# The S5 recurrence runs as jobs inside the slots of the SSD stage

### What is the reference?

```python
x = x + 0.5 * swiglu(rmsnorm(x, ffn1_norm), ...)
u, z, xbc, dt_raw = split(rmsnorm(x, mix_norm) @ w_in)   # S5 u: 512 channels
# S5: 32 channel groups x 16 channels, each drives 64 complex diagonal states
bu = einsum('blgh,gph->lbgp', u, bbar)                   # re and im
x_ = associative_scan(x[t] = abar * x[t-1] + bu[t])      # re and im
y  = Re(C x_) + d_skip * u
v  = gelu(y);  o5 = v * sigmoid(v @ s5_w_glu + s5_b_glu)
# SSD (Mamba-2): causal conv of width 4, 24 heads x 64, 4 groups, chunks of 128,
#   D skip, silu(z) gate and grouped RMSNorm -> o_ssd
x = x + concat(o5, o_ssd) @ w_out
x = x + 0.5 * swiglu(rmsnorm(x, ffn2_norm), ...);  y = rmsnorm(x, final_norm)
```

### What does the change do?

The S5 stage and the barrier behind it are gone. Each of the 16 row groups has an input job "sbu" in slot 3 + 7i/2 and two output jobs "sy" three or four slots later; the scan and the phase products stand in the slots between. U, the block inputs' weights and the phase table of one row group at a time are loaded from DRAM; the phase tables are made by GpSimd during the first FFN, before by VectorE after the projection. The GLU is twenty jobs in slots 66 to 69. The SSD's outputs of groups 0 to 2 are stored to DRAM and loaded again at slot 62. The small matmuls that make the S5 tables stand between the projection's matmuls, and the dt stores moved from GpSimd's queue to SyncE's. The core of the diff:

```diff
+    def s5_in(i):
+        return 3 + 7 * i // 2
+
+    def s5_out(i):
+        return s5_in(i) + (3 if i % 2 else 4)
+
...
+        for i_ in range(16):
+            if K_ == s5_out(i_):
+                add_jobs((K_, 3), ("sy", 0, 0, i_), ("sy", 0, 1, i_))
+            if K_ == s5_in(i_):
+                add_jobs((K_, 3), ("sbu", 0, 0, i_))
+        if K_ >= 66 and K_ < 70:
+            n0_, n1_ = ((0, 4), (4, 8), (8, 14), (14, 20))[K_ - 66]
+            add_jobs((K_, 3), *[("glu", 0, n_ // 4, n_ % 4) for n_ in range(n0_, n1_)])
...
+    def load_u_sp(i):
+        if i >= 2:
+            sp.wait_ge(sem("v_out"), 32 * (i - 1))
+            wait_full(sp, "sy", 0, 1, i - 2)
+        for q in range(2):
+            g = 2 * i + q
+            sp.dma_start(out=U[i % 2][:, q, :], in_=u_scr[16 * g:16 * g + 16].rearrange("c j b -> j c b")).then_inc(sem("ul%d" % (i % 2)), 16)
+        sp.dma_start(out=Bq[i % 2], in_=b_scr[:, i]).then_inc(sem("bl%d" % (i % 2)), 16)
+
+    def load_e_sp(i):
+        if i:
+            sp.wait_ge(sem("rem"), i)
+        sp.dma_start(out=E, in_=e_scr[:, i]).then_inc(sem("el"), 16)
+
+    def store_v_sp(i):
+        sp.wait_ge(sem("gelu"), i + 1)
+        for q in range(2):
+            sp.dma_start(out=v_scr[:, 2 * i + q], in_=U[i % 2][:, q, 0:272]).then_inc(sem("v_out"), 16)
+
...
+    def s5_slot_sp(K):
+        for i in range(16):
+            if K == s5_out(i) + 2:
+                store_v_sp(i)
+        for i in range(1, 16):
+            if K == s5_in(i) - 1 and i >= 2:
+                load_u_sp(i)
+            if K == s5_in(i):
+                load_e_sp(i)
...
+        if K == 62:
+            sp.wait_ge(sem("st_s5"), 48)
+            sp.wait_ge(sem("v_out"), 512)
+            sp.wait_ge(sem("omst"), 192)
+            for t in range(4):
+                sp.dma_start(out=om[t][:, 0:9, :], in_=om_scr[:, t]).then_inc(sem("omin%d" % t), 16)
+        if K == 64:
+            wait_full(sp, "z", 3, 4, 2)
+            for kt in range(4):
+                sp.dma_start(out=vch[:, kt], in_=v_scr[:, 8 * kt:8 * kt + 8, :, 0:256].rearrange("j g c b -> (g c) j b")).then_inc(sem("v_in"), 16)
+                sp.dma_start(out=vsm[:, kt], in_=v_scr[0:4, 8 * kt:8 * kt + 8, :, 256:272].rearrange("j g c b -> (g c) j b")).then_inc(sem("v_in"), 16)
+
...
+    def s5_slot_pool(K):
+        for i in range(16):
+            if K == s5_in(i) + 1:
+                wait_evac(pool, "sbu", 0, 0, i)
+                pool.tensor_tensor(out=T1[:, 0], in0=T1[:, 0], in1=T2[:, 1], op=ALU.add)
+                pool.tensor_tensor(out=T1[:, 1], in0=T1[:, 1], in1=T2[:, 0], op=ALU.subtract).then_inc(sem("wv"), 1)
+            if K == s5_in(i) + 3:
+                pool.wait_ge(sem("rem"), i + 1)
+                if i:
+                    wait_full(pool, "sy", 0, 1, i - 1)
+                pool.tensor_tensor(out=plast[:, 0, i:i + 1], in0=T1[:, 0, 255:256], in1=T3[:, 1, 255:256], op=ALU.subtract)
+                pool.tensor_tensor(out=plast[:, 1, i:i + 1], in0=T1[:, 1, 255:256], in1=T3[:, 0, 255:256], op=ALU.add)
+                pool.tensor_tensor(out=hist[:, 0, 1:256], in0=T1[:, 0, 0:255], in1=T3[:, 1, 0:255], op=ALU.subtract)
+                pool.tensor_tensor(out=hist[:, 1, 1:256], in0=T1[:, 1, 0:255], in1=T3[:, 0, 0:255], op=ALU.add).then_inc(sem("hist"), 1)
+
...
+        elif kind == "sbu":
+            pe.wait_ge(sem("ul%d" % (m % 2)), 32 * (m // 2 + 1))
+            pe.wait_ge(sem("bl%d" % (m % 2)), 16 * (m // 2 + 1))
+            for c in range(2):
+                for q in range(2):
+                    mm = pe.matmul(bank[64 * q:64 * q + 64, 256 * c:256 * c + 256], Bq[m % 2][:, c, 64 * q:64 * q + 64], U[m % 2][:, q, 0:256], start=True, stop=True)
+        elif kind == "sy":
+            q, gg = tt, 2 * m + tt
+            if m == 0 and q == 0:
+                pe.wait_ge(sem("tz"), 128)
+            pe.matmul(bank[:, 0:272], Tz[:, gg, :], U[m % 2][:, q, 0:272], start=True, stop=False)
+            if q == 0:
+                pe.wait_ge(sem("hist"), m + 1)
+                pe.wait_ge(sem("hs0"), m + 1)
+            for c in range(2):
+                mm = pe.matmul(bank[:, 0:272], Cblk[64 * q:64 * q + 64, m, c, :], hist[64 * q:64 * q + 64, c, :], start=False, stop=(c == 1))
+            if q == 0:
+                for c in range(2):
+                    for r in range(2):
+                        mm = pe.matmul(bank[64 * r:64 * r + 64, 272 + 16 * c:288 + 16 * c], Bq[m % 2][:, c, 64 * r:64 * r + 64], U[m % 2][:, r, 272:288], start=True, stop=True)
+        elif kind == "glu":
+            if tt == 0 and m == 0:
+                pe.wait_ge(sem("w_glu"), 16)
+                pe.wait_ge(sem("v_in"), 128)
+            n = 512 if tt < 4 else 64
+            for k4 in range(4):
+                rhs = vch[:, k4, :, 64 * tt:64 * tt + 64] if tt < 4 else vsm[:, k4]
+                mm = pe.matmul(bank[:, :n], wglu[:, k4, m * 128:(m + 1) * 128], rhs, start=(k4 == 0), stop=(k4 == 3))
...
     def ssd_pe():
+        for i in (17, 18, 19):
+            u_wait(pe, i)
+        pe.wait_ge(sem("d_act"), D_ACT["wt"])
+        pe.wait_ge(sem("ktab"), 8)
...
+    def gelu_act(K):
+        for i in range(16):
+            if K == s5_out(i) + 1:
+                wait_evac(act, "sy", 0, 1, i)
+                act.activation(out=U[i % 2][:, :, 0:272], in_=Yb, func=AF.Gelu_apprx_tanh).then_inc(sem("gelu"), 1)
...
+    def s5_job_dve(i, kind, g, q, m):
+        dve.wait_ge(sem("a_full"), i + 1)
+        bank = ps[i % 3]
+        if kind == "sbu":
+            dve.wait_ge(sem("el"), 16 * (m + 1))
+            dve.wait_ge(sem("fpre"), 2)
+            if m:
+                dve.wait_ge(sem("hist"), m)
+            X = bank.rearrange("p (c b) -> p c b", c=2)
+            dve.tensor_tensor(out=T1, in0=X, in1=E[:, 0, None, :].to_broadcast([128, 2, 256]), op=ALU.mult)
+            dve.tensor_tensor(out=T2, in0=X, in1=E[:, 1, None, :].to_broadcast([128, 2, 256]), op=ALU.mult).then_inc(sem("a_dve"), 1)
+            return
+        if q == 0:
+            dve.tensor_tensor(out=fin[0][:, m, :], in0=fin[0][:, m, :], in1=bank[:, 272:288], op=ALU.add)
+            dve.tensor_tensor(out=fin[1][:, m, :], in0=fin[1][:, m, :], in1=bank[:, 288:304], op=ALU.add).then_inc(sem("fin"), 1)
+            if m:
+                dve.wait_ge(sem("gelu"), m)
+        dve.scalar_tensor_tensor(out=Yb[:, q, :], in0=U[m % 2][:, q, 0:272], scalar=s5v[:, 2 * m + q:2 * m + q + 1], in1=bank[:, 0:272],
+                                 op0=ALU.mult, op1=ALU.add).then_inc(sem("a_dve"), 1)
+
+    def s5_scan_dve(K):
+        for i in range(16):
+            if K == s5_in(i) + 1:
+                dve.wait_ge(sem("wv"), i + 1)
+                rbc = mag8[:, i:i + 1].to_broadcast([128, 256])
+                dve.tensor_tensor_scan(out=T2[:, 0, :], data0=rbc, data1=T1[:, 0, :], initial=0.0, op0=ALU.mult, op1=ALU.add)
+                dve.tensor_tensor_scan(out=T2[:, 1, :], data0=rbc, data1=T1[:, 1, :], initial=0.0, op0=ALU.mult, op1=ALU.add).then_inc(sem("scan"), 1)
+            if K == s5_in(i) + 2:
+                dve.wait_ge(sem("scan"), i + 1)
+                dve.tensor_tensor(out=T1, in0=T2, in1=E[:, 0, None, :].to_broadcast([128, 2, 256]), op=ALU.mult)
+                dve.tensor_tensor(out=T3, in0=T2, in1=E[:, 1, None, :].to_broadcast([128, 2, 256]), op=ALU.mult).then_inc(sem("rem"), 1)
...
+    def ec_pool():
+        pool.wait_ge(sem("pow"), 1)
+        for q in range(4):
+            if q:
+                pool.wait_ge(sem("es"), 32 * q)
+            pool.tensor_copy(out=Ec4[:, :, 0], in_=cn8[:, 4 * q:4 * q + 4])
+            step_pool(pool.tensor_copy(out=Es4[:, :, 0], in_=sn8[:, 4 * q:4 * q + 4]))
+            for k in range(8):
+                w = 1 << k
+                for a, e in ((0, min(w, 64)), (64, 128))[:1 + w // 128]:
+                    sh = [128, 4, e - a]
+                    C_, S_ = Ec4[:, :, w - 1:w].to_broadcast(sh), Es4[:, :, w - 1:w].to_broadcast(sh)
+                    f0, f1, f2, f3 = [f_[:, :, 0:e - a] for f_ in ef]
+                    pool.tensor_tensor(out=f0, in0=Ec4[:, :, a:e], in1=C_, op=ALU.mult)
+                    pool.tensor_tensor(out=f1, in0=Es4[:, :, a:e], in1=S_, op=ALU.mult)
+                    pool.tensor_tensor(out=f2, in0=Ec4[:, :, a:e], in1=S_, op=ALU.mult)
+                    step_pool(pool.tensor_tensor(out=f3, in0=Es4[:, :, a:e], in1=C_, op=ALU.mult))
+                    pool.tensor_tensor(out=Ec4[:, :, w + a:w + e], in0=f0, in1=f1, op=ALU.subtract)
+                    step_pool(pool.tensor_tensor(out=Es4[:, :, w + a:w + e], in0=f2, in1=f3, op=ALU.add))
+            pool.dma_start(out=e_scr[:, 4 * q:4 * q + 4, 0, :], in_=Ec4).then_inc(sem("es"), 16)
+            pool.dma_start(out=e_scr[:, 4 * q:4 * q + 4, 1, :], in_=Es4).then_inc(sem("es"), 16)
+        pool.wait_ge(sem("es"), 128)
+
...
     def tensor_program():
         pe.wait_ge(sem("k0"), 2)
         norm_pe(0, 0)
         ffn_pe(0)
         u_pe()
-        s5_pe()
```

(215 more changed lines are left out.)

402 lines of the change are left out of this document (142 added, 260 removed).

### Where does the old version spend its time?

One profiled execution on the slowest core, in us unless ns is written; L12 is line 12 of the kernel. 1 busy time (PEld: TensorE's weight loads), 2 busy tenths in 40 slices (PEclk: granted clock), 3 DMA queues, 4 the chain that ended last, 5 costly groups with the idle time before them and its releaser, 6 DMA issues.

```text
span 1939.8 us, 31616 instructions; the slowest of 8 cores (1921.4 to 1939.8 us)
## 1 busy us (share of the span) xinstructions
PE 1699.8 (88%) x10193; PEld 854.6 (44%) x10193; DVE 976.2 (50%) x1819; ACT 629.4 (32%) x1123; POOL 489.8 (25%) x542
## 2 busy tenths in 40 slices
PE   5999999999971446998997988968999999999997
PEld 1454564654540112443343443423444545656545
DVE  3543332345477971676766667672244433323345
ACT  4421111133440233664564654631221111111344
POOL 1110010067022653455464374440010100100000
PEclk9999999999985568998998998968999999999999
DMA  9714050022246236445335335366204230500012
GB/s 199 146 27 72 1 85 14 1 41 79 83 113 84 47 79 110 83 76 106 85 82 107 80 77 101 84 147 205 44 15 84 34 65 1 98 1 1 21 60 101
DMA packets 113259, 142.53 MB, mean 73 GB/s; under 512 B 18296, under 2 KB 87888, under 8 KB 111296
## 3 DMA queue, kind: packets, MB, share of 16 engines
q1 hardware_dynamic: 90384, 90.34, 19.0%
q0 software_dynamic: 22720, 50.18, 15.7%
HBM read 150.45 MB, written 38.93 MB: 98 GB/s over the span
## 4 chain that ended last, share of the span: by engine, by line
PE 73%; DVE 6%; DMA 6%; issue 4%; POOL 4%; SPq 3%; ACT 3%; DVEq 0%; POOLq 0%; ACTq 0%
PE ps L401 16%; PE ps L428 15%; PE ps L435 15%; PE ps L941 9%; PE ps L1309 6%; PE ps L954 3%; POOL arena L755 2%; PE ps L333 2%; DMA x<-xT 2%; DMA x<-ssd 1%; DMA arena<-vsc 1%; PE ps L1485 1%; SPq L1457 1%; PE ps L982 1%; ACT L1115 1%
## 5 line engine op out<-in xcount | busy, mean ns | idle before, releaser
L491 DVE TENSOR_TENSOR arena<-ps,arena 128x464 bf16<-128x464 f32 (+1 forms) x220 | 131.5, 598 | 464.0 <-PE ps L435 384.4
L428 PE MATMUL ps<-h,arena 128*128 128x464 bf16 (+1 forms) x1760 | 355.5, 344 | 8.2 <-DVE h L341 5.5
L435 PE MATMUL ps<-h,arena 128*128 128x464 bf16 (+1 forms) x1760 | 352.9, 344 | 0.0
L401 PE MATMUL ps<-arena 128*128 128x464 bf16 (+1 forms) x1760 | 325.6, 344 | 3.8 <-DVE arena L491 2.0
L459 ACT ACTIVATE arena<-ps 128x464 f32<-128x464 f32 (+1 forms) x220 | 114.8, 523 | 641.7 <-PE ps L428 628.7
L941 PE MATMUL ps<-h,arena 128*128 128x512 bf16 (+1 forms) x1280 | 263.3, 357 | 9.8 <-POOLq L293 9.3
L475 DVE SCALAR_TENSOR_TENSOR x<-ps,x 128x464 f32<-128x464 f32 (+1 forms) x320 | 190.8, 598 | 121.7 <-PE ps L401 114.8
L428 PEld LDWEIGHTS ps<-h,arena 128*128 128x128 bf16 x1760 | 172.7, 98 | 156.8 <-issue 15.2
L401 PEld LDWEIGHTS ps<-arena 128*128 128x128 bf16 x1760 | 172.0, 98 | 150.1 <-issue 7.5
L435 PEld LDWEIGHTS ps<-h,arena 128*128 128x128 bf16 x1760 | 172.9, 98 | 143.4 <-issue 1.6
L941 PEld LDWEIGHTS ps<-h,arena 128*128 128x128 bf16 x1280 | 109.5, 103 | 127.8 <-issue 32.6
(11 more groups left out here) (259 smaller groups left out, 1944.0 us busy)
## 6 DMA issues: line engine op xcount, KB each, us to landing
x<-esc SPq DMA_DIRECT2D x32, 384.0 KB, 5.4
x<-ssd SPq DMA_DIRECT2D x64, 192.0 KB, 3.4
ssds<-x SPq DMA_DIRECT2D x64, 192.0 KB, 2.1
arena<-ffn_wg POOLq DMA_DIRECT2D x22, 512.0 KB, 12.1
arena<-ffn_wu POOLq DMA_DIRECT2D x22, 512.0 KB, 14.3
arena<-ffn_wd POOLq DMA_DIRECT2D x22, 512.0 KB, 23.0
arena<-w_ssd POOLq DMA_DIRECT2D x8, 1024.0 KB, 14.6
x<-x_scr SPq DMA_DIRECT2D x8, 1024.0 KB, 18.1
```

The lines of the kernel that those rows point to most:

```text
L401: mm = pe.matmul(po[:, :w], wd_s(b, fc)[:, dc * 128:(dc + 1) * 128], actb[T % 2][:, fc, :w], start=(fc == 0), stop=(fc == G - 1))
L428: mm = pe.matmul(pg[:, :w], wg_s(b, fc)[:, kc * 128:(kc + 1) * 128], h[:, kc, t0:t0 + w], start=(kc == 0), stop=(kc == 7))
L435: mm = pe.matmul(pu[:, :w], wu_s(b, fc)[:, kc * 128:(kc + 1) * 128], h[:, kc, t0:t0 + w], start=(kc == 0), stop=(kc == 7))
L491: dve.tensor_tensor(out=actb[T % 2][:, fc, :w], in0=ps[2 + n % 2][:, :w], in1=sg[n % 2][:, :w], op=ALU.mult).then_inc(sem("prod"), 1)
```

### How fast was the old version?

| what | before |
|---|---|
| time, median of 3 | 1942.26 us |
| time of the profiled execution | 1940.86 us |
| span of its slowest core (core 3) | 1939.8 us |
| PE busy in the span | 1699.8 us (88%) |
| DVE busy | 976.2 us (50%) |
| ACT busy | 629.4 us (32%) |
| POOL busy | 489.8 us (25%) |
| chain that ended last, PE's share | 73% |

### What was predicted before the run?

TensorE was taken to set the pace outside a 214 us hole where VectorE and GpSimd were busier. Terms -150 + 24 + 35 + 12 = -79 us took 1942 to about 1865 us, range 1820 to 1910 us.

### Did it help?

Change in run time: +2.7%.

The kernel after the change takes 1990.78 us (median of 4 runs, 1989.23 to 1992.14) against 1939.83 us before it: 1.0267 times as long, 95% interval 1.0245 to 1.0289, about 51 us slower. In a few of the timed executions the cores of a die ran at a lower clock; the medians count these, the ratios and their intervals leave them out. The profiled execution took 1989.23 us; its slowest core is core 6.

What follows compares the result with a forecast made beforehand.

Steps and rivals of the forecast that it cites:

- The hole closes, -150 us: Between last projection matmuls (561.0 us) and first SSD decay matmuls (775.0 us): of 214 us, about 64 stay, 150 go.
- The lead-in: What stays before the SSD: 33.1 us of projection matmuls, small table matmuls and first loads, about 64 us.
- TensorE's S5 work is paid in full, +24 us: In the SSD slots, TensorE already busy 181 of 200 us: its S5 work, some 24 us at full clock, adds fully.
- VectorE comes above 90% and costs 35 us: In the first SSD groups, 93 us more work lifts VectorE above 90%; its later results hold TensorE up, 35 us.
- the sum: The forecast's total of hole, TensorE, VectorE and GLU terms: -150 + 24 + 35 + 12 = -79 us.
- The GLU at the end, +12 us: At the SSD's end, twenty VectorE products and the reload of outputs cost about 12 us beyond what last slots hide.
- The phase tables on GpSimd cost nothing: Beside the first FFN, tables built on GpSimd cost nothing, since TensorE sets the pace there.
- The way to a slower kernel: VectorE hides nothing, 93, 24 and 18 us return, lead-in 80 us: about 1943 us; slower by over 2% had 0.03.

### Why was the prediction wrong?

The prediction was 1865 us, faster; measured were 1990.78 us, slower. The main cause of the measured outcome: the 57 SSD slots that carry S5 jobs became 146.7 us longer (450.0 to 596.7 us), more than the 126.8 us by which the SSD starts earlier. Taken away one at a time from the changed kernel, the waits for reloaded inputs were worth 27 us, the gelu's function-table switches 31 us and VectorE's recurrence work 35 us; taken away together they were worth 91 us, and the kernel took 1897.53 us, 0.9799 of the time before. That the three add up fits engines that work in order and hand over in every slot, so that whatever holds one of them holds all. With the three gone the slots took 505.7 us; the cause of these last 56 us of growth stays open.

- **The hole closes, -150 us.** Right in kind, too large: the SSD's first slot comes 126.8 us earlier and the first three slots together give 3.0 us. The lead-in had been put at 64 us, among it 33.1 us of projection matmuls, of which 14.5 us ran only after the hole, past 775.0 us; it came to about 84 us. After the change ScalarE stands idle 27.6 us in it, until the S5 tables have been stored to DRAM out of the space that the projections will overwrite, and TensorE then waits 24.3 us for ScalarE:

```profile
ACT arena L1198 <- DMA kt_scr<-arena: 27.6, 1, 27.6
PE ps L1031 <- ACT arena L1204: 24.3, 1, 24.3
```

- **TensorE's S5 work is paid in full, +24 us.** Not borne out as far as it was tested. The reason given was that TensorE is busy 181 of 200 us in the SSD. But with the three other costs out, cutting the S5 matmuls from 256 or 272 columns to 16 took 12.6 of their 32.2 us away and changed 1897.53 us to 1898.27 us: TensorE waited instead, 83 us for 71. What the other 19.6 us cost stays open.
- **VectorE comes above 90% and costs 35 us.** The size was met, by luck: with VectorE's S5 operations cut to 16 columns 35 us came back, with an uncertainty of 7 us, but for another reason. VectorE was busy 133 of 200 us, not above 90%. What the traces show is that it hands banks back late: between slots 3 and 60 TensorE waited 28.7 us for VectorE, against 0.8 us before the change and 12.6 us with the operations cut. That this is the whole mechanism was not shown.
- **What the sum left out.** This is the step that failed: the slots were priced at 59 us, by the work of TensorE and VectorE alone, and what the change needs around that work stood at nothing. The inputs of each row group now come from DRAM through SyncE's queue, in order behind the landing of a store: 27 us. The gelu, which before the change stood in a stage of its own, now stands between exp and silu and switches ScalarE's table twice for each row group: 31 us. Taken away together with the 35 us of VectorE these gave 91 us; 56 us of growth are left, for which the sum had only TensorE's 24 us. So the slots cost 147 us where 59 had been forecast, 88 us of the miss, of which some 32 us have no known cause.
- **The GLU at the end, +12 us.** Mis-sized: slots 65 and 66 and the stretch behind them are 25.0 + 11.3 = 36 us longer. The products, 19.8 us, were near the 19 us expected; what was not is the time until v has landed. This is SyncE's queue after the change (start, duration, line); issues that take 0.3 to 0.6 us elsewhere take up to 10.93 us:

```profile
1289.82 8.86 SPq L801 DMA_DIRECT2D ssds<-x  x1
...
1301.26 5.10 SPq L850 DMA_DIRECT2D h<-v_scr  x1
1306.41 10.93 SPq L851 DMA_DIRECT2D h<-v_scr  x1
1317.39 4.74 SPq L850 DMA_DIRECT2D h<-v_scr  x1
```

  TensorE's first GLU matmul waits 13.8 us for the last of the v loads (L850, L851), and the slots' own stores stand behind. But the queue was slow before the first of them: the store at 1289.82 us already took 8.86 us. Four loads of the SSD's outputs, 1152 KB each, had been issued from 1279 us on and the weights of the GLU and the output projection at 1288 us, and the profile has the DMA engines busy all the time from 1280 to 1310 us. How much of the 36 us belongs to v and how much to these was not tested.
- **The phase tables on GpSimd cost nothing.** Right within 1 us or so: GpSimd makes them in the first 200 us (busy 110 us there, 19 us before the change), and the first FFN's last matmul ends at 526.2 us against 525.0 us, mean of the cores.
- **The way to a slower kernel.** It was named as VectorE's 93, TensorE's 24 and the GLU's 18 us all coming back, 1943 us. The outcome went past it, and by other terms: the reloads and the table switches, which it did not name, and the part that stays open.

The misses add up: 20 us on the start (150 against 129.8), 88 us in the slots and 24 us at the end make 132 us, and 1865 + 132 = 1997 us, near the 1990.78 us measured (the prediction had started from 1942 us, and the traces differ by 53.1 us on the mean of the cores, the times by 51).

### What carries over to other kernels?

Work moved from a stage of its own into the slots of a lockstep stage should be priced by what it makes each in-order engine hold: the table a function needs, the load that stands behind a store in one queue, and the shared bank that is freed last. A stage in which the busiest engine is at 90% and the others at 50 to 70% has no room that can be read off these shares: here 70 us of VectorE's work cost 35 us with VectorE idle a third of the time, while 12.6 us taken off TensorE's work brought nothing once the other costs were out. Nor does the chain of waits price a cause: 66 us under the names of the reloads were worth 27 us. The idle time that such waits make is paid again through TensorE's clock, 21 us on unchanged projection matmuls in this kernel.

### What did the runs show of the hardware that had not been expected?

A product on VectorE that takes 0.68 us took 3.23 us when a long GpSimd operation ran beside it. The timeline after the change, VectorE's and GpSimd's rows (start, duration):

```profile
862.92 0.68 DVE L1442 TENSOR_TENSOR arena<-arena 128x512 f32<-128x512 f32 x1
863.21 3.00 POOL L1015 TENSOR_TENSOR arena<-arena 128x1536 bf16<-128x1536 bf16 x1 [6.00 <-DVE arena L1387]
863.52 3.23 DVE L1443 TENSOR_TENSOR arena<-arena 128x512 f32<-128x512 f32 x1
...
866.68 0.54 DVE L1395 TENSOR_TENSOR x<-x,ps 128x384 f32<-128x384 f32 x1
```

L1442 and L1443 are the same product with another half of the phase table. L1443 starts when GpSimd's squares are under way and ends only after they have. Five of its sixteen instances took 3.23 to 3.24 us, the others 0.69 us or less, about 5 x 2.55 = 13 us more on VectorE. Beside each of the five GpSimd's L1015 had begun 0.3 us before and took its 3.0 us; beside none of the other eleven did it run. L1442, which had been running when L1015 began, kept its 0.68 us. The Trainium skill, page "GPSIMD Engine Reference", section "Specifications", lists the SBUF interfaces as shared with VectorE, with contention for VectorE instructions with two SBUF inputs; L1443 reads both its inputs from SBUF, and the trace agrees. Whether this makes part of the 35 us that VectorE's S5 operations cost was not tested by itself: with VectorE's S5 operations cut to 16 columns the same line took 3.0 us in all, mean of the cores, against 23.7 us.
